# A mixture-of-experts loop with three places for the split weights of an expert in place of two, and its waits counted in blocks

## The diff under test

A place is added: three places of three pieces each, 72 KB a partition for hi and 72 KB for raw and lo, where there were 48 KB and 48 KB. The load of a piece now waits for the product in the last block of the third expert back. For that room the residual x1 and the gate gt2 leave SBUF during the loop: the shared expert's result is gated and added to x1 ahead of the loop, the sum is stored in DRAM, ScalarE waits for this store at block 1, and the final stage loads the sum and the gate again; its first weighted row starts the sum instead of being added to the shared result. A block whose expert is not new still counts up the semaphores of its pieces, so that they are waited for by block number; TensorE's look-ups go from two ahead of gate and up and two ahead of down to one an expert slot, kept from one body to the next within a pair of blocks; ScalarE makes two look-ups a block, VectorE one. ScalarE and VectorE take the first piece ahead of the block's rows, the second ahead of the results and of the activation, the third, now of the same block as the others, at the end. ScalarE copies both halves of a block's result; VectorE copied one of them.

```diff
-        blktab = at("blktab", [1, 6, P], 4, I32)
-        T_EXPERT, T_NEW, T_COUNT, T_FILLS, T_BEFORE, T_PLACE = range(6)
+        blktab = at("blktab", [1, 5, P], 4, I32)
+        T_EXPERT, T_NEW, T_FILLS, T_BEFORE, T_SLOT = range(5)
+        NPL = 3
...
-        mhi = at("mhi", [P, 6, 2048], 104, R)
-        mlo = at("mlo", [P, 6, 2048], 152, R)
-        wraw = at("wraw", [P, 6, 2048], 152)
+        mhi = at("mhi", [P, 3 * NPL, 2048], 52, R)
+        mlo = at("mlo", [P, 3 * NPL, 2048], 124, R)
+        wraw = at("wraw", [P, 3 * NPL, 2048], 124)
...
-            new = look(sp, T_NEW, b, 2)
-            for place in range(2):
+            new = look(sp, T_NEW, b, NPL)
+            for place in range(NPL):
                 with sp.If(new == place + 1):
-                    e, n, before = (look(sp, row, b, most) for row, most in ((T_EXPERT, NE - 1), (T_COUNT, NE), (T_BEFORE, NBLK)))
-                    s = 3 * place + pc
-                    with sp.If(n > 2):
+                    e, before = look(sp, T_EXPERT, b, NE - 1), look(sp, T_BEFORE, b, NBLK)
+                    with sp.If(before > 0):
 
                         sp.wait_ge((gu0_done, gu_done, dn_done)[pc], before)
                         sp.sem_inc(place_free, 1)
+                    s = 3 * place + pc
                     if pc < 2:
...
+                sp.wait_ge(x1f, 2 * TT)
+                sp.dma_start(x1_dram.rearrange("(t p) d -> p t d", p=P), x1[:, :, :]).then_inc(x1_out, 16)
...
                 for tile in CH[("down",)]["tiles"]:
                     dve.wait_ge(tile_done, tile["n"] + 1)
                     t, h = divmod(tile["t"], 2)
-                    dve.tensor_copy(shacc[:, t, 512 * h:512 * h + 512], PS[:, tile["bank"], :]).then_inc(emptied["D"], 1)
+                    half_cols = slice(512 * h, 512 * h + 512)
+                    dve.tensor_tensor(shacc[:, t, half_cols], PS[:, tile["bank"], :], gt2[:, half_cols], ALU.mult).then_inc(emptied["D"], 1)
+                    dve.wait_ge(emptied["D"], tile["nth"])
+                    dve.tensor_tensor(x1[:, t, half_cols], x1[:, t, half_cols], shacc[:, t, half_cols], ALU.add).then_inc(x1f, 1)
...
-                def hi(i, u, back, k, pc):
-
-                    b, par, there = block_of(i, u, back, k)
-                    if not there:
-                        return
-                    new = look(act, T_NEW, b, 2)
-                    for place in range(2):
+                def hi(b, new, fills, pc):
+
+                    for place in range(NPL):
                         with act.If(new == place + 1):
                             s = 3 * place + pc
-                            act.wait_ge(wland[s], look(act, T_FILLS, b, NE) * (32 if pc < 2 else 16))
+                            act.wait_ge(wland[s], fills * (32 if pc < 2 else 16))
                             act.activation(mhi[:, s, :], wraw[:, s], ACT.Copy).then_inc(mhi_done[pc], 1)
+                    with act.If(new == 0):
+                        act.wait_ge(mhi_done[pc], b)
+                        act.sem_inc(mhi_done[pc], 1)
 
                 def silu(i, u, k):
                     b, par, there = block_of(i, u, 1, k)
@@ -1714,31 +1722,38 @@
                         act.wait_ge(dn_done, b + 1)
                         if some(b - 1):
                             act.wait_ge(y_out[par], sent(i, u, 3))
-                        act.activation(ysb[:, par, 0:512], PS[:, 4 + 2 * par, :], ACT.Copy).then_inc(y_a, 1)
+                        act.activation(ysb[:, par, 0:512], PS[:, 4 + 2 * par, :], ACT.Copy)
+                        act.activation(ysb[:, par, 512:], PS[:, 5 + 2 * par, :], ACT.Copy).then_inc(y_a, 1)
 
                 def body(i, u, k):
+                    b, par, there = block_of(i, u, 0, k)
+                    if there:
+                        new, fills = look(act, T_NEW, b, NPL), look(act, T_FILLS, b, NE)
+                        if isinstance(b, int) and b == 1:
+                            act.wait_ge(x1_out, 16)
+                        hi(b, new, fills, 0)
                     rows_hi(i, u, k)
                     hidden_hi(i, u, k)
+                    if there:
+                        hi(b, new, fills, 1)
                     result(i, u, k)
-                    hi(i, u, 0, k, 0)
-                    hi(i, u, 0, k, 1)
                     silu(i, u, k)
-                    hi(i, u, 1, k, 2)
+                    if there:
+                        hi(b, new, fills, 2)
...
             @block.vector
             def _(dve):
-                def lo(i, u, back, k, pc):
-
-                    b, par, there = block_of(i, u, back, k)
-                    if not there:
-                        return
-                    new = look(dve, T_NEW, b, 2)
-                    for place in range(2):
+                def lo(b, new, pc):
+
+                    for place in range(NPL):
                         with dve.If(new == place + 1):
                             s = 3 * place + pc
-                            dve.wait_ge(mhi_done[pc], look(dve, T_COUNT, b, NE))
+                            dve.wait_ge(mhi_done[pc], b + 1)
                             dve.tensor_tensor(mlo[:, s, :], wraw[:, s, :], mhi[:, s, :].bitcast(F), ALU.subtract).then_inc(mlo_done[pc], 1)
+                    with dve.If(new == 0):
+                        dve.wait_ge(mlo_done[pc], b)
+                        dve.sem_inc(mlo_done[pc], 1)
 
                 def hidden(i, u, k):
...
-                def result(i, u, k):
-                    b, par, there = block_of(i, u, 3, k)
+                def body(i, u, k):
+                    b, par, there = block_of(i, u, 0, k)
                     if there:
-                        dve.wait_ge(dn_done, b + 1)
-                        if some(b - 1):
-                            dve.wait_ge(y_out[par], sent(i, u, 3))
-                        dve.tensor_copy(ysb[:, par, 512:], PS[:, 5 + 2 * par, :]).then_inc(y_d, 1)
-
-                def body(i, u, k):
+                        new = look(dve, T_NEW, b, NPL)
+                        lo(b, new, 0)
                     rows_lo(i, u, k)
                     hidden_lo(i, u, k)
-                    result(i, u, k)
-                    lo(i, u, 0, k, 0)
-                    lo(i, u, 0, k, 1)
...
                     hidden(i, u, k)
-                    lo(i, u, 1, k, 2)
...
 
...
                     if there:
-                        count, place = look(pe, T_COUNT, b, NE), look(pe, T_PLACE, b, 1)
-                        pe.wait_ge(xT_lod, b * 2 + 2)
-                        for pc in range(2):
-                            pe.wait_ge(mlo_done[pc], count)
-                            s = DS(place * 3 + pc, 1)
-                            for c in range(4):
-                                mm = mm3(pe, PS[:, par, :], xT_hi[:, par, 4 * pc + c], xT_lo[:, par, 4 * pc + c],
-                                         mhi_gu[:, s, :, c, :], mlo_gu[:, s, :, c, :], pc == 0 and c == 0, pc == 1 and c == 3)
-                            mm.then_inc(gu_done if pc else gu0_done, 1)
-
-                def down(i, u, k):
+                        if pc == 0:
+                            pe.wait_ge(xT_lod, b * 2 + 2)
+                        pe.wait_ge(mlo_done[pc], b + 1)
+                        s = DS(slot + pc, 1)
+                        for c in range(4):
+                            mm = mm3(pe, PS[:, par, :], xT_hi[:, par, 4 * pc + c], xT_lo[:, par, 4 * pc + c],
+                                     mhi_gu[:, s, :, c, :], mlo_gu[:, s, :, c, :], pc == 0 and c == 0, pc == 1 and c == 3)
+                        mm.then_inc(gu_done if pc else gu0_done, 1)
+
+                def down(i, u, k, slot):
                     b, par, there = block_of(i, u, 2, k)
                     if there:
...
+                        pe.wait_ge(mlo_done[2], b + 1)
                         if some(b - 1):
                             pe.wait_ge(y_a, b - 1)
-                            pe.wait_ge(y_d, b - 1)
-                        s = DS(place * 3 + 2, 1)
+                        pe.wait_ge(hT_lod, b + 1)
+                        s = DS(slot + 2, 1)
                         for c in range(2):
                             for n in range(2):
                                 w = slice((2 * c + n) * 512, (2 * c + n + 1) * 512)
@@ -1832,11 +1840,21 @@
                                          c == 0, c == 1)
                         mm.then_inc(dn_done, 1)
 
+                def slot_of(i, u, back, k):
+                    b, par, there = block_of(i, u, back, k)
+                    return look(pe, T_SLOT, b, 3 * NPL - 3) if there else None
+
+                last_slot = [None]
+
                 def body(i, u, k):
+
+                    before = last_slot[0] if u and k is None else slot_of(i, u, 2, k)
+                    slot = last_slot[0] = slot_of(i, u, 1, k)
                     turn_rows(i, u, k)
                     turn_hidden(i, u, k)
-                    gate_up(i, u, k)
-                    down(i, u, k)
```

(89 more changed lines are left out.)

## The program it belongs to

```python
def _moe(h, w_router, b_router, w_gate, w_up, w_down, ws_gate, ws_up, ws_down):
    t, d = h.shape
    scores = jax.nn.sigmoid((h @ w_router).astype(jnp.float32))
    sel = scores + b_router.astype(jnp.float32)
    group_score = lax.top_k(sel.reshape(t, N_EXPERT_GROUPS, N_EXPERTS // N_EXPERT_GROUPS), 2)[0].sum(-1)
    _, top_groups = lax.top_k(group_score, TOPK_GROUPS)
    group_mask = (top_groups[:, :, None] == jnp.arange(N_EXPERT_GROUPS)[None, None, :]).any(axis=1)
    sel = jnp.where(jnp.repeat(group_mask, N_EXPERTS // N_EXPERT_GROUPS, axis=1), sel, -jnp.inf)
    _, eidx = lax.top_k(sel, TOP_K)
    gate_w = jnp.take_along_axis(scores, eidx, axis=1)
    gate_w = gate_w / gate_w.sum(-1, keepdims=True) * ROUTED_SCALE
    a = t * TOP_K
    e_flat = eidx.reshape(-1).astype(jnp.int32)
    tok_flat = jnp.repeat(jnp.arange(t, dtype=jnp.int32), TOP_K)
    w_flat = gate_w.reshape(-1)
    order = jnp.argsort(e_flat)
    e_sorted = e_flat[order]
    counts = jnp.zeros((N_EXPERTS,), jnp.int32).at[e_flat].add(1)
    padded = (counts + MOE_BLOCK - 1) // MOE_BLOCK * MOE_BLOCK
    pad_end = jnp.cumsum(padded)
    pad_start = pad_end - padded
    grp_start = jnp.cumsum(counts) - counts
    dest = pad_start[e_sorted] + jnp.arange(a, dtype=jnp.int32) - grp_start[e_sorted]
    n_blocks = -(-(a + N_EXPERTS * (MOE_BLOCK - 1)) // MOE_BLOCK)
    slots = n_blocks * MOE_BLOCK
    slot_tok = jnp.full((slots,), t, jnp.int32).at[dest].set(tok_flat[order])
    slot_w = jnp.zeros((slots,), h.dtype).at[dest].set(w_flat[order].astype(h.dtype))
    blk_e = jnp.minimum(jnp.searchsorted(pad_end, jnp.arange(n_blocks, dtype=jnp.int32) * MOE_BLOCK, side='right'), N_EXPERTS - 1)
    h_pad = jnp.concatenate([h, jnp.zeros((1, d), h.dtype)], axis=0)

    def step(acc, blk):
        tok, w, e = blk
        xb = h_pad[tok]
        hid = jax.nn.silu(xb @ w_gate[e]) * (xb @ w_up[e])
        return acc.at[tok].add((hid @ w_down[e]) * w[:, None]), None

    routed, _ = lax.scan(step, jnp.zeros((t + 1, d), h.dtype),
                         (slot_tok.reshape(n_blocks, MOE_BLOCK), slot_w.reshape(n_blocks, MOE_BLOCK), blk_e))
    shared = (jax.nn.silu(h @ ws_gate) * (h @ ws_up)) @ ws_down
    return shared + routed[:t]
...
def _layer(x, ctx_s, c, c_ctx, ...):
...
    x = x + gt1 * _merge(o_na, o_sc, o_gla, ...)
    tokens = _modulate(x, g_norm2, sh2, sc2).reshape(-1, d)
    y = _moe(tokens, w_router, b_router, w_exp_gate, w_exp_up, w_exp_down, w_sh_gate, w_sh_up, w_sh_down)
    x = x + gt2 * y[:n_lat].reshape(x.shape)
...
def reference(x, c, ctx, ...):
...
    return _rmsnorm(x, g_final)
```

## The kernel as it stood

| what | before |
|---|---|
| time, median of 3 runs | 1921.11 us (1917.93 to 1924.97) |
| the profiled execution, its own time | 1918.38 us |
| span of the profile | 1916.4 us |
| TensorE (PE) busy in the span | 1644.7 us, 86% |
| VectorE (DVE), ScalarE (ACT), GpSimd (POOL) busy | 55%, 41%, 18% |
| row gathers in the loop (one a block) | 68 |
| loads of an expert's down weights (one an expert) | 52 |
| moved by DMA in the span | 312.56 MB, mean 163 GB/s |

### Profiler output for the unedited kernel

The page is one execution under the profiler, slowest core; times in us unless marked ns, Lnnn a source line. Parts: engine busy times, 40 slices in busy tenths (PEclk is TensorE's granted clock), DMA queues, the critical chain, the costliest instruction groups (busy, mean ns, idle before and its releaser), DMA issues. The chain is left out here.

```text
span 1916.4 us, 31851 instructions
## 1 busy us (share of the span) xinstructions
PE 1644.7 (86%) x7656; PEld 1316.0 (69%) x7657; DVE 1052.4 (55%) x1287; ACT 789.4 (41%) x1008; POOL 354.4 (18%) x316
## 2 busy tenths in 40 slices
PE   3898999977889889999768799989988988899844
PEld 1787888844657768888557677777777766777631
DVE  2527852223654342243356666775766777667738
ACT  3315641234533222222121355665655666455600
POOL 1000000000000000000010234543444454434420
PEclk9898999977899989999889899998999999999977
DMA  8221112204232312323321567886777788767737
GB/s 332 83 66 29 35 53 66 88 28 154 80 98 96 110 45 90 108 88 109 143 73 59 169 210 249 296 294 229 254 279 261 269 293 294 258 237 236 246 129 286
DMA packets 118118, 312.56 MB, mean 163 GB/s; under 512 B 39542, under 2 KB 41854, under 8 KB 109344
## 3 DMA queue, kind: packets, MB, share of 16 engines
q1 hardware_dynamic: 97824, 276.28, 42.3%
q0 software_dynamic: 20224, 35.37, 5.3%
HBM read 309.47 MB, written 40.81 MB: 183 GB/s over the span
## 5 line engine op out<-in xcount | busy, mean ns | idle before, releaser
L1741 DVE TENSOR_TENSOR mlo<-wraw,mhi 128x2048 fp32r<-128x2048 f32 x156 | 356.0, 2291 | 154.7 <-ACT mhi L1684 153.7
L1684 ACT ACTIVATE mhi<-wraw 128x2048 fp32r<-128x2048 f32 x156 | 297.0, 1917 | 140.9 <-DMA wraw<-in_w_exp_up_dram 67.0
L226 DVE TENSOR_TENSOR wlo<-raw,whi 128x2048 fp32r<-128x2048 f32 x51 | 116.6, 2291 | 308.7 <-ACT whi L218 308.7
L231 PE MATMUL PS<-mhi,xT_hi 128*128 x544 | 232.2, 427 | 52.3 <-issue 29.6
L218 ACT ACTIVATE whi<-raw 128x2048 fp32r<-128x2048 f32 x51 | 97.5, 1913 | 369.6 <-PE PS L233 367.2
L233 PE MATMUL PS<-mlo,xT_hi 128*128 x544 | 224.6, 413 | 0.0
L232 PE MATMUL PS<-mhi,xT_lo 128*128 x544 | 223.7, 411 | 0.0
L1661 POOL DMA_INDIRECT y_dram<-ysb,slotcur x68 | 115.9, 1705 | 385.0 <-DVE ysb L1771 380.4
L231 PE MATMUL PS<-hT_hi,whi 128*128 128x512 f32 x416 | 164.6, 396 | 14.0 <-PEq L1024 6.1
L231 PEld LDWEIGHTS PS<-mhi,xT_hi 128*128 128x128 f32 x544 | 110.4, 203 | 82.0 <-issue 60.1
L232 PE MATMUL PS<-hT_hi,wlo 128*128 128x512 f32 x416 | 163.8, 394 | 0.0
(11 more groups left out here) (354 smaller groups left out, 2955.9 us busy)
## 6 DMA issues: line engine op xcount, KB each, us to landing
wraw<-in_w_exp_gate_dram SPq DMA_DIRECT2D x104, 512.0 KB, 4.4
wraw<-in_w_exp_up_dram SPq DMA_DIRECT2D x104, 512.0 KB, 5.5
wraw<-in_w_exp_down_dram SPq DMA_DIRECT2D x52, 1024.0 KB, 5.4
raw<-in_w_in_dram SPq DMA_DIRECT2D x36, 1024.0 KB, 5.0
wmr<-in_w_mod_dram SPq DMA_DIRECT2D x32, 512.0 KB, 4.2
yb<-y_dram SPq DMA_DIRECT2D x8, 2048.0 KB, 10.2
wm<-in_w_mod_dram SPq DMA_DIRECT2D x8, 1024.0 KB, 14.8
raw<-in_w_branch_gla_dram SPq DMA_DIRECT2D x4, 1024.0 KB, 4.9
```

Of the source, the lines that this page charges most:

```text
L226: dve.tensor_tensor(wlo[:, i % NSPLIT], raw[:, i % NRAW], whi[:, i % NSPLIT].bitcast(F), ALU.subtract)\
L231: pe.matmul(o, ahi, bhi, start=start, stop=False)
L1684: act.activation(mhi[:, s, :], wraw[:, s], ACT.Copy).then_inc(mhi_done[pc], 1)
L1741: dve.tensor_tensor(mlo[:, s, :], wraw[:, s, :], mhi[:, s, :].bitcast(F), ALU.subtract).then_inc(mlo_done[pc], 1)
```

## On the chip

Run time went down by 3.3%.

| what | before | after |
|---|---|---|
| time, median | 1921.32 us (1917.93 to 1924.97) | 1858.38 us (1857.33 to 1860.46) |
| ratio | 1 | 0.9673 (0.9653 to 0.9694) |
| span of the profile | 1916.4 us | 1857.5 us |
| block loop, first row transpose to end of the last down product | 772.6 us | 703.6 us |
| from there to the end | 69.4 us | 75.1 us |

The kernel became 63 us faster; the prediction was 37 us. Of the 58.9 us between the two profiled executions, the loop gave 69 us, the final stage took 5.7 us back, and the loop began 4.6 us later.

A forecast was written before the change was run, and what follows sets the result against it. The prediction took TensorE to pace the block loop, with 74 us of its waits on the path; -17 (look-ups) - 30 (late rows) + 7 (final stage) + 3 (ahead of loop) = -37 us, 1921 to 1884 us, range 1860 to 1910 us.

The forecast's parts named there:

- TensorE sets the pace at 9.4 us a block: Loop over 68 blocks of routed rows: TensorE is slowest, 46 matmuls a block need 9.4 us, 68 blocks 641 us.
- some 740 us: The prediction's length for the block loop before the change, against 641 us of TensorE's matmul work.
- The third place takes 30 us off the 47 us of two waits for late rows: Block loop: TensorE waits 26.0 us for hidden rows, 20.9 us for split rows; longer load time removes 30 us.
- TensorE's look-ups go from four a block to one and a half, which returns 17 of 27.4 us: Block loop: TensorE waits 27.4 us for its sequencer's look-ups ahead of gate/up and down; fewer look-ups return about 17 us.
- the strongest way to be slower: Block loop: VectorE, 9.1 us plus hand-overs, and ScalarE, weight piece before rows, pace as now; 1931 us, slower 0.08.
- The added traffic of the final stage costs 7 us: Final stage: reading back 2 MB of x1 and 0.5 MB of gate at 294 GB/s, 8 us, counted as 7 us.
- the 3 us ahead of the loop: Ahead of the block loop: the store of x1 and the extra adds cost about 3 us.

## Review

### Why the prediction had the direction right and the gain too small

**The main cause of the measured 63 us is the third place for an expert's weights.** With the third place, and with the order of work on ScalarE and VectorE and TensorE's look-ups kept as before, the kernel took 1860.4 us against 1920.6 us of the kernel before on the same chip (ratio 0.9677, 0.9633 to 0.9722); the whole change has 0.9673. That kernel also holds some smaller parts of the change, which no run tried apart from the place; how far the trace tells them from it is said below. The other two parts nearly cancel: with the third place and the look-ups moved but the order of pieces kept, the ratio is 0.9515 (1825.6 us), so the moved look-ups give (0.9677 - 0.9515) x 1921 = 31 us on top of the place, and the new order takes (0.9673 - 0.9515) x 1921 = 30 us back. Each of the two depends on the other: with the look-ups as before the new order cost only 5 us, and with the new order the moved look-ups gave only 6 us (ratio 0.9705 with the new order and the look-ups as before), both within the intervals.

The total was only 26 us off because errors cancelled, which is luck: in the loop the place gave 64 us where the prediction had 30, the look-ups 34 where it had 17, and the order of pieces took 29 us that it did not have.

- **TensorE sets the pace at 9.4 us a block: right.** A block without a stall took 9.33 us in the traces of before and after; the mean went from 11.0 to 10.0 us. (The loop before lasted 772.6 us from its first row transpose, not some 740 us.)

- **The third place takes 30 us off the 47 us of two waits for late rows: this step failed; the term was mis-sized.** With the third place, and order and look-ups as before, the loop became 64 us shorter, from 772.6 to 708.6 us. The prediction took its sum from the list of waits, and that list lacks the slow matmuls behind the stalls: steps of 0.3 to 0.6 us between two matmuls of one product, where 0.226 us is the least, cost 37.8 us before and 10.2 us with the third place, 28 us that no term held. (7 us of either are steps of 0.31 to 0.33 us that every kernel has, about one a block; nearly all the rest is at the lower clock.) The waits for hidden rows went from 29.8 to 0.6 us, and 8 us went from the gap ahead of gate/up. The other wait of the 47 us, 20.9 us named after `xT_lo`, was not for rows at all, as the next point shows. How a late weight piece turned into such losses is seen in one block of the kernel before, by its timeline (start and length in us, engine, line, operation; idle time before it):

```profile
1263.14 1.92 ACT L1684 ACTIVATE mhi<-wraw 128x2048 fp32r<-128x2048 f32 x1 [2.85 <-DMA wraw<-in_w_exp_up_dram]
...
1265.09 2.29 DVE L1741 TENSOR_TENSOR mlo<-wraw,mhi 128x2048 fp32r<-128x2048 f32 x1 [2.12 <-ACT mhi L1684]
...
1267.30 0.42 DVE L1749 TENSOR_TENSOR mhid<-PS,msg 128x256 f32<-128x256 f32 x1
```

```profile
1265.75 1.04 PE L1792 MATMUL PS<-ident,xg 128*128 128x128 f32 x8
1267.77 0.50 PE L1802 MATMUL PS<-ident,mhid 128*128 128x128 f32 x2 [0.98 <-DVE mhid L1749]
1269.62 0.49 PE L231 MATMUL PS<-mhi,xT_hi 128*128 x1 [1.35 <-issue]
...
1271.31 0.63 PE L231 MATMUL PS<-mhi,xT_hi 128*128 x1
1271.74 0.63 PE L232 MATMUL PS<-mhi,xT_lo 128*128 x1
```

  The up piece lands 2.85 us late for ScalarE, so VectorE splits it late and reaches the hidden rows only at 1267.30; TensorE stands for 0.98 us, then for 1.35 us more for the look-ups, and after that its matmuls start 0.43 us apart in place of 0.23 us. With the third place, and order and look-ups as before, ScalarE waited for no weight piece in the loop. Before, it waited 112 us for them (1100 to 1850 us; total, times, longest):

```profile
ACT mhi L1684 <- DMA wraw<-in_w_exp_up_dram: 67.0, 51, 3.5
ACT mhi L1684 <- DMA wraw<-in_w_exp_down_dram: 45.0, 31, 3.6
```

  The trace shows the place at work: 139 of 150 loads left SyncE before the product had ended for which two places would have made them wait, and a piece was taken 18.3 us after the issue of its load in place of 7.5 us (medians). What it doesn't separate is SyncE's own pace. Before, the loads of the late pieces left SyncE 5.0 us, by the median, after their place had come free, because SyncE was still at earlier loads and their look-ups; and the change takes one look-up off each load, so that SyncE needs 3.6 us in place of 4.0 us from a new expert's first piece to its second (medians, waits taken out). So a part of the 64 us may be due to the shorter loads, or to the copy of results that left VectorE. No run has these with two places and the order of before, so their share stays open.

- **TensorE's look-ups go from four a block to one and a half, which returns 17 of 27.4 us: a price by number, which the runs don't bear out.** Moving the look-ups to the head of the body in the kernel before, with two places, gave 17 us (1901.1 us, ratio 0.991, 0.9884 to 0.9937); that this is the predicted size is luck, as on top of the third place the move gave 31 us, and with the new order as well 6 us. Before, the two look-ups ahead of down cost next to nothing (0.2 us in the loop) and the two ahead of gate/up nearly all of 60.4 us. The trace shows why it depends on what stands ahead of them: in the block above the sequencer's two reads of the table run from 1267.77 to 1269.28 us, right behind the wait for the hidden rows. Where nothing holds it the sequencer is ahead of the array (0.04 us from the last hidden transpose to the first matmul of gate/up in 27 blocks of before, with the same two look-ups). So in these traces a look-up costs nothing while the sequencer is ahead, and shows in full when the sequencer has just been held at a wait. The 20.9 us put down to `xT_lo` were look-ups as well: in all 14 of these waits the product started 0.38 to 0.41 us after the second look-up had ended, and without look-ups in that place the wait ahead of gate/up fell from 60.4 to 2.1 us. The Trainium skill, Perfetto Trace Analysis, section "Sequencer-only Instruction (DRAIN, etc)", says that the profiler reports only the execution of a sequencer's instruction, not the wait for semaphores ahead of it; the trace agrees, in that a table read has 0.30 us by its median there, and the time in which the sequencer stood has no record of its own.

- **The new order of pieces wasn't priced; with the look-ups moved it cost 30 us.** The prediction named it only as part of the strongest way to be slower. The timeline of the kernel after, in a block with a new expert:

```profile
1271.32 1.92 ACT L1689 ACTIVATE mhi<-wraw 128x2048 fp32r<-128x2048 f32 x1 [3.55 <-DMA wraw<-in_w_exp_down_dram]
...
1274.27 1.92 ACT L1689 ACTIVATE mhi<-wraw 128x2048 fp32r<-128x2048 f32 x1 [1.04 <-issue]
...
1277.04 0.39 ACT L1717 ACTIVATE hT_hi<-PS 128x256 fp32r<-128x256 f32 x1
...
1279.63 0.42 DVE L1778 TENSOR_TENSOR hT_lo<-PS,hT_hi 128x256 fp32r<-128x256 f32 x1
```

```profile
1280.31 0.79 PE L231 MATMUL PS<-mhi,hT_hi 128*128 x1 [3.37 <-ACT ysb L1726]
```

  The down piece lands 3.55 us late, two pieces stand ahead of the hidden rows, and the down product waits 3.37 us, until 0.26 us after `hT_lo` was done (the profile names the wait after `ysb`, but these results belong to a later block than the product needs). Over the loop that makes 28.5 us ahead of down, where before there were 0.2 us. With the order put back the wait is 0.9 us and the kernel 1825.6 us.

- **The added traffic of the final stage costs 7 us: right within 1.3 us.** It takes 75.1 us in place of 69.4 us. (By the prediction's own figures, 2.5 MB at 294 GB/s, the read-back alone is 8.5 us and not 8.) For the 3 us ahead of the loop, which the prediction took from no row, there is no answer: the loop began 4.6 us later in this pair, but among the runs that share this added work it began from 1071.5 to 1079.1 us, against 1074.4 us before.

- **The way to be slower, that VectorE at 9.1 us of work paces the loop as before: didn't happen.** With the order put back, six blocks in a row that each split three pieces took 9.3 to 10.0 us, so that VectorE's work fits under TensorE's, or nearly. In the same run one block near the end of the longest stretch of new experts took 13.2 us, with weight pieces up to 1.9 us late for ScalarE again: three loads of 3.6 us on SyncE take longer than a block of TensorE.

### What to carry to other kernels

A late operand in a pipeline of several engines costs more than its own wait: add what the engine's own sequencer does behind that wait, and the matmuls at the lower clock after it, before a change's gain is read from a list of waits. A third buffer is worth trying where one engine takes weight pieces and rows from one queue and rows wait behind pieces; keep the rows that another engine needs soonest ahead of pieces that may land late. When a change has several parts, run the parts, and run them both with and without each other: here two of them nearly cancelled, and the kernel with one of them put back was 30 us faster than the whole.

### What was not expected of the hardware

The granted clock of TensorE was 0.94 to 0.97 in the five windows of 100 us from 1200 to 1700 us before, and 1.00 in all of them with the third place and the look-ups as before, although TensorE was still only 93 to 95% busy there. The first row is of before, the others are with the third place:

```profile
1200.00:1300.00 100.00, 86.75 (x393) 71.16 (x392) 77.52 (x69) 65.75 (x69) 45.45 (x35) 0.94 0.85 292
```

```profile
1200.00:1300.00 100.00, 93.21 (x453) 78.08 (x452) 79.68 (x68) 76.24 (x87) 60.78 (x40) 1.00 0.85 302
1300.00:1400.00 100.00, 93.88 (x455) 78.29 (x453) 63.92 (x60) 63.02 (x77) 47.22 (x40) 1.00 0.80 276
```

With the third place the blocks had stalls of up to 1.6 us ahead of gate/up in these windows; in the block of the kernel before that is shown above, the engine had stood for 0.98 and then for 1.35 us before its matmuls slowed. The slow matmuls, of 512 columns, start 0.427 us apart and the fast ones 0.226 us, at the two levels of 1.2 and 2.4 GHz. The Trainium skill, TensorE: Matmul & The Clock Gate, section "Back-to-back issue gap", puts the gap of an isolated matmul at the higher clock at columns / 2.4 GHz + 2.5 ns, an estimate of 0.216 us for 512 columns. The trace has 0.226 us here, and the measurement decides.
